# Gate and up products of a SwiGLU: six pairs of weight tiles done with seven half products of sums of blocks instead of eight

## What was changed

In each of the five SwiGLUs, pairs 2 to 7 of hidden tiles (tiles 4 to 15) no longer form two plain products for their gate, and, except in pair 4, for their up part. Two weight tiles by 1024 inputs and the activations by 512 tokens are seen as matrices of 2 by 2 blocks, and their product is made from seven block products instead of eight (a Winograd form of Strassen's method): eleven times in each SwiGLU, 55 times in all. A block product is 4 groups of three matmuls with 256 columns. The seven are, in order, A1, E3, B2, A12, C1, B22, C4. Their accumulators are copied from bank to bank by ScalarE (`b` after A1, `c` after B2), so that later block products add onto them. VectorE forms four sums of the weight blocks for each (`sums_of`), and sums of the activations' halves once in each SwiGLU (`halves_step`). For every hidden tile the factor `rs` of the up part moves to the addition onto `h`.

```diff
+SEVEN = {p: (up,) for p, up in ((2, True), (3, True), (4, False), (5, True), (6, True), (7, True))}
+PLAIN, OF_3, OF_24, OF_1 = range(4)
+A1, E3, B2, A12, C1, B22, C4 = range(7)
+W_B, W_C, W_E = (5, 2), (6, 7), (3, 4)
...
     def ffn(self, f, scale, gain):
...
+            if seven and i % 2 == 0:
+                if i == 2 * min(SEVEN):
+                    self.until(halves)
+                    self.pace = 0.0
+                    self.give_back()
+                    self.ready_banks()
+                self.seven_products(f, i, None)
+                for j in (i, i + 1):
+                    self.ffn_silu(f, j)
+            if seven and seven[0]:
+                if i % 2 == 0:
+                    self.seven_products(f, i, hid[i:i + 2])
+                continue
...
+    def seven_products(self, f, i, hid):
+        self.begin_product(None)
+        a = self.free[0]
+        for n in range(7):
+            self.half_product(n, a)
+            self.between(n, a, i, hid)
+            if n in (E3, A12, B22, C4):
+                if n == A12:
+                    self.made()
+                self.u += 1
+                self.split_ahead(n)
+            self.after(n, a, f, i, hid)
+        self.w += 1
+        if hid:
+            self.up_w = self.w - 1
+            for j in (i, i + 1):
+                self.ffn_low(f, j, hid[j - i])
...
 class Tensor(Program):
+    def ready_banks(self):
+        self.wait_ge(*k.rs_v.at(self.rs_n(), "rows"))
+        for b in W_B + W_C:
+            self.e.matmul(k.ps[b][:, 0:256], k.hn[0][0][:, 0:128], k.hn[0][0][:, 0:256], start=True, stop=True)
...
+    def half_product(self, n, a):
+        unit, at, b = ((0, 0, a), (1, 0, W_E[x]), (2, 0, W_B[x]), (0, 4, a), (3, 0, W_C[x]), (3, 4, W_B[x]), (2, 4, W_C[x]))[n]
+        self.wait_ge(k.w_hi, u0 + unit + 1)
+        self.wait_ge(k.w_lo, u0 + unit + 1)
...
+        elif n == B2:
+            self.wait_ge(*k.se_a.at(w, "b"))
+        elif n == C1:
+            self.wait_ge(*k.se_a.at(w, "c"))
+        elif n == C4:
+            self.wait_ge(*k.se_a.at(w, "s"))
...
 class Scalar(Program):
+    def between(self, n, a, i, hid):
+        if n == A1:
+            self.wait_ge(*k.se_p.at(w, "a1"))
+            self.e.activation(k.ps[W_B[x]][:, 0:256], k.ps[a][:, 0:256], ACT.Copy).then_inc(*k.se_a.up(w, "b"))
+        elif n == B2:
+            self.wait_ge(*k.se_p.at(w, "b2"))
+            self.e.activation(k.ps[W_C[x]][:, 0:256], k.ps[W_B[x]][:, 0:256], ACT.Copy).then_inc(*k.se_a.up(w, "c"))
+        elif n == A12:
+            self.e.activation(k.third[:, :], k.ps[W_E[x]][:, 0:256], ACT.Copy, scale=-1.0).then_inc(*k.se_a.up(w, "e"))
+        elif n == C1:
+            self.e.activation(to[:, 256:512], k.ps[W_C[x]][:, 0:256], ACT.Copy).then_inc(*k.se_a.up(w, "s"))
...
+    def ffn_silu(self, f, i):
+        self.wait_ge(*k.se_v.at(self.w - 1, "c2" if i % 2 else "c1"))
+        self.e.activation(g[:, :], g[:, :], ACT.Silu).then_inc(*k.ffn_s.up(NH * f + i, "silu"))
+
+    def ffn_low(self, f, i, hid):
+        self.wait_ge(*k.se_v.at(self.w - 1, "c2" if i % 2 else "c1"))
+        self.e.activation(hid[0][:, :], k.tmp(i % 2)[:, :], ACT.Copy).then_inc(*k.ffn_a.up(NH * f + i, "hi"))
...
 class Vector(Program):
     def split_unit(self, u):
+        if part == OF_3:
+            self.sums_of(u)
         self.wait_ge(k.w_hi, u + 1)
+        x = k.tmp(3) if part == OF_3 else raw
+        self.e.tensor_tensor(lo[:, 0:n], x[:, 0:n], hi[:, 0:n].bitcast(F), ALU.subtract).then_inc(k.w_lo, 1)
+
+    def sums_of(self, u):
+        e.tensor_tensor(k.tmp(3)[:, :], a11, a21, ALU.add).then_inc(*k.add_v.up(m, "s3"))
+        e.tensor_tensor(a21, a21, a22, ALU.add).then_inc(*k.add_v.up(m, "s1"))
+        self.wait_ge(*k.add_v.at(m, "s1"))
+        e.tensor_tensor(a11, a11, a21, ALU.add).then_inc(*k.add_v.up(m, "s2"))
+        self.wait_ge(*k.add_v.at(m, "s2"))
+        e.tensor_tensor(a12, a12, a11, ALU.add).then_inc(*k.add_v.up(m, "s4"))
+
+    def after(self, n, a, f, i, hid):
+        if n == A12:
+            self.wait_ge(k.unit_done, self.u)
+            if hid is None:
+                e.tensor_tensor(g0[:, 0:256], k.ps[a][:, 0:256], rs[:, 0:256], ALU.mult).then_inc(k.took, 1)
...
+            self.flush()
+        elif n == C1:
+            e.scalar_tensor_tensor(out=to[:, 256:512], ...).then_inc(*k.se_v.up(w, "c22"))
+        elif n == B22:
+            self.wait_ge(k.unit_done, self.u)
+            e.scalar_tensor_tensor(out=to[:, 0:256], ...).then_inc(*k.se_v.up(w, "c21"))
+            self.wait_ge(*k.se_v.at(w, "c21"))
+            if hid is None:
+                e.tensor_tensor(g1[:, :], g1[:, :], rs[:, :], ALU.mult).then_inc(*k.se_v.up(w, "c2"))
...
+            self.flush()
+        elif n == C4:
+            self.wait_ge(k.unit_done, self.u)
+            if hid is None:
+                e.tensor_tensor(g0[:, 256:512], k.ps[W_C[x]][:, 0:256], rs[:, 256:512], ALU.mult).then_inc(*k.se_v.up(w, "c1"))
...
+            self.flush()
...
     def add_h(self, i, scale, f=None):
+        if f is not None:
+            self.e.scalar_tensor_tensor(out=g[:, :], in0=b[:, :], scalar=scale, in1=k.rs[:, :],
+                                        op0=ALU.mult, op1=ALU.mult).then_inc(*k.ffn_h.up(8 * f + i, "rs"))
+            self.e.tensor_tensor(k.h[i][:, :], k.h[i][:, :], g[:, :], ALU.add).then_inc(k.took, 1)
```

More of the change, by code:

```diff
@@ L130, in __init__ @@
         self.units, self.marks = plan_units(ins)
+        self.loads, self.raw_of, self.spl_of = [], [], []
+        released = []
+        for u, (src, n, part) in enumerate(self.units):
+            if src is not None:
+                self.loads.append([src, n if part == PLAIN else 1024, u])
+            back = 1 if part == OF_24 else 0
+            self.raw_of.append(len(self.loads) - 1 - back)
+            self.loads[-1 - back][2] = u
+            self.spl_of.append(u if u < NSPL else self.spl_of[released[u - NSPL]])
+            if part in (OF_3, OF_1):
+                released.insert(u - 1, u)
+            else:
+                released.append(u)
         sem = lambda n: ctx.enter_context(nc.semaphore(n))
@@ L151, in __init__ @@
         self.o_v, self.o_p, self.out_a, self.out_v = steps("o_v", "gain got"), steps("o_p", "turn"), sem("out_a"), sem("out_v")
-        self.ffn_a, self.ffn_v = steps("ffn_a", "silu hi"), steps("ffn_v", "up lo")
+        self.ffn_s, self.ffn_a, self.ffn_v, self.ffn_h = (steps(n, x) for n, x in (("ffn_s", "silu"), ("ffn_a", "hi"), ("ffn_v", "lo"), ("ffn_h", "rs")))
+        self.add_v, self.se_p = steps("add_v", "s3 s1 s2 s4"), steps("se_p", "a1 b2 c1")
+        self.se_a, self.se_v = steps("se_a", "b c e s"), steps("se_v", "c22 c21 c2 c1")
+        self.ft_v, self.ft_a = steps("ft_v", "d x t3 t2 l1 t4 l3 l2 l4"), steps("ft_a", "h1 h3 h2 h4")
         self.sp_a, self.sp_v = steps("sp_a", "abs exp ln inv"), steps("sp_v", "u m ratio rest out")
@@ L254, in slot, with half_raw, turned @@
         return self.placed[key]
+    def half_raw(self, u):
+        r = self.raw_of[u]
+        return self.raw[r % NRAW], self.raw_in[r % NRAW], 16 * (r // NRAW + 1)
+    def turned(self, n):
+        return self.slot(F_T[n], 2, R), self.slot(F_T[n] + 2, 2, R)
     def part(self, i, h):
@@ L319, in __init__ @@
         self.qk_took, self.v_took = {}, {}
+        self.w, self.up_w, self.adds = 0, None, 0
     def wait_ge(self, sem, value):
@@ L465, in add_h_all @@
             self.product(xs, ready)
-            self.add_h(i, scale)
+            self.add_h(i, scale, f)
             self.h_new(i, gain)
@@ L472, in ffn @@
         hid = [k.pair(2 * i, 2 * i + 1) for i in range(NH)]
+        self.f, halves = f, self.halves(f)
+        self.pace = F_PACE
         for i in range(NH):
+            seven = SEVEN.get(i // 2)
             if f == 0 and i == 0:
@@ L477, in ffn @@
                 self.ffn_up(f, i, hid[i])
+                self.work.append(halves)
                 continue
[L479 to L482, removed]
+            if seven and i % 2 == 0:
[7 more added lines that the diff above has]
+                    self.ffn_silu(f, j)
@@ L483, in ffn @@
+            if seven and seven[0]:
+                if i % 2 == 0:
+                    self.seven_products(f, i, hid[i:i + 2])
+                continue
+            if not seven:
+                self.product_h()
+                if i == 0:
+                    self.norm_ready()
+                    self.work.append(halves)
+                self.ffn_gate(f, i)
             self.product_h()
             self.ffn_up(f, i, hid[i])
-        self.add_h_all(hid, lambda i: (k.ffn_a.at(NH * f + i, "hi"), k.ffn_v.at(NH * f + i, "lo")), scale, gain)
+        self.banks_back()
@@ new lines, in ffn, with halves @@
+        self.add_h_all(hid, lambda i: (k.ffn_a.at(NH * f + i, "hi"), k.ffn_v.at(NH * f + i, "lo")), scale, gain, f)
+    def halves(self, f):
+        for n in range(9):
+            self.halves_step(f, n)
+            yield
+    def seven_products(self, f, i, hid):
```

(301 more changed lines are left out.)

22 lines of the change are left out of this document (11 added, 11 removed).

## What the kernel has to compute

```python
def _swiglu(x, w_gate, w_up, w_down):
    hid = jax.nn.silu(jnp.einsum('bsd,df->bsf', x, w_gate)) * jnp.einsum('bsd,df->bsf', x, w_up)
    return jnp.einsum('bsf,fd->bsd', hid, w_down)

for l in range(DEPTH):                      # DEPTH = 2
    h = h + 0.5 * _swiglu(_rmsnorm(h, ffn1_norm[l]), ffn1_w_gate[l], ffn1_w_up[l], ffn1_w_down[l])
    h = h + _hybrid_mixer(_rmsnorm(h, mix_norm[l]), w_in[l], ...)
    h = h + 0.5 * _swiglu(_rmsnorm(h, ffn2_norm[l]), ffn2_w_gate[l], ffn2_w_up[l], ffn2_w_down[l])
...                                         # a third block, whose SwiGLU uses w_ffn_in_2, w_ffn_out_2
```

## Where the time went without the edit

| what | value |
| --- | --- |
| median of 3 executions | 3306.19 us (3305.55 to 3307.79) |
| profiled execution: time / span | 3308.55 us / 3306.8 us |
| busy: PE / PEld / DVE / ACT / POOL | 3235.3 / 2648.8 / 1749.6 / 1253.2 / 50.0 us |
| same, share of the span | 98% / 80% / 53% / 38% / 2% |
| chain that ended last | PE 85%, DVE 7%, ACT 5%, issue 2%, the rest 2% |
| mean granted TensorE clock | 0.993 |

### Its profile

The page is one execution under the profiler, slowest core; times in us unless marked ns, Lnnn a source line. Parts: engine busy times, 40 slices in busy tenths (PEclk is TensorE's granted clock), DMA queues, the critical chain, the costliest instruction groups (busy, mean ns, idle before and its releaser), DMA issues.

```text
span 3306.8 us, 38503 instructions
## 1 busy us (share of the span) xinstructions
PE 3235.3 (98%) x15134; PEld 2648.8 (80%) x15134; DVE 1749.6 (53%) x2556; ACT 1253.2 (38%) x1766; POOL 50.0 (2%) x98
## 2 busy tenths in 40 slices
PE   8999999999999999999999999999999999999998
PEld 7888876688888888887668888888888888888887
DVE  4443464765443444336565644447666677454433
ACT  4222334443222322223554422336455476332222
POOL 0000000000000000000000000000000000000000
PEclk9999999999999999999999999999999999999999
DMA  4333322113333333332211333323322333333331
GB/s 152 96 94 95 99 80 67 39 43 113 97 93 95 100 96 97 94 96 92 69 46 26 117 96 95 98 89 112 96 83 81 92 93 104 104 95 97 100 90 65
DMA packets 110082, 296.48 MB, mean 90 GB/s; under 512 B 23520, under 2 KB 34784, under 8 KB 109904
## 3 DMA queue, kind: packets, MB, share of 16 engines
q1 hardware_dynamic: 91696, 278.70, 27.8%
q0 software_dynamic: 4000, 12.70, 1.4%
q10 hardware_dynamic: 14208, 2.63, 0.4%
HBM read 291.03 MB, written 2.95 MB: 89 GB/s over the span
## 4 chain that ended last, share of the span: by engine, by line
PE 85%; DVE 7%; ACT 5%; issue 2%; ACTq 1%; DMA 1%; DVEq 0%; SPq 0%
PE ps L797 26%; PE ps L799 25%; PE ps L798 25%; PE ps L806 2%; ACT wh L1372 2%; DVE mf L2137 1%; DVE wl L1950 1%; ACT L1363 1%; PE ps L1262 1%; PE ps L1142 1%; PE ps L1109 1%; ACTq L1662 0%; PE ps L811 0%; PE ps L1268 0%; PE ps L1258 0%
## 5 line engine op out<-in xcount | busy, mean ns | idle before, releaser
L1372 ACT ACTIVATE wh<-raw 128x1024 fp32r<-128x1024 f32 (+3 forms) x581 | 566.5, 976 | 1614.4 <-PE ps L799 1580.1
L797 PE MATMUL ps<-hnh,wh 128*128 128x512 f32 x2712 | 1074.7, 396 | 4.3 <-DVE wl L1950 1.7
L798 PE MATMUL ps<-hnl,wh 128*128 128x512 f32 x2712 | 1058.0, 390 | 0.0
L799 PE MATMUL ps<-hnh,wl 128*128 128x512 f32 x2712 | 1057.9, 390 | 0.0
L1950 DVE TENSOR_TENSOR wl<-raw,wh 128x1024 fp32r<-128x1024 f32 (+3 forms) x581 | 652.0, 1122 | 586.8 <-ACT wh L1372 584.2
L797 PEld LDWEIGHTS ps<-hnh,wh 128*128 128x128 f32 x2712 | 510.8, 188 | 127.6 <-issue 25.4
L799 PEld LDWEIGHTS ps<-hnh,wl 128*128 128x128 f32 x2712 | 510.4, 188 | 108.0
L798 PEld LDWEIGHTS ps<-hnl,wh 128*128 128x128 f32 x2712 | 511.0, 188 | 104.0 <-issue 2.2
L797 PE MATMUL ps<-mr,wh 128*128 128x512 f32 x1300 | 509.2, 392 | 1.0 <-DVE mr L2449 0.5
L799 PE MATMUL ps<-mr,wl 128*128 128x512 f32 x1300 | 506.2, 389 | 0.0
L798 PE MATMUL ps<-mr,wh 128*128 128x512 f32 x1300 | 505.8, 389 | 0.0
(11 more groups left out here) (293 smaller groups left out, 2332.9 us busy)
## 6 DMA issues: line engine op xcount, KB each, us to landing
raw<-in_w_in SPq DMA_DIRECT2D x140, 512.0 KB, 3.5
raw<-in_ffn_w_gate SPq DMA_DIRECT2D x88, 512.0 KB, 3.5
raw<-in_ffn_w_up SPq DMA_DIRECT2D x88, 512.0 KB, 3.5
raw<-in_ffn_w_down SPq DMA_DIRECT2D x64, 512.0 KB, 3.5
raw<-in_w_ffn_in SPq DMA_DIRECT2D x44, 512.0 KB, 3.5
raw<-in_ffn_w_down SPq DMA_DIRECT2D x32, 384.0 KB, 3.1
raw<-in_w_out SPq DMA_DIRECT2D x32, 256.0 KB, 2.7
mf<-cs_rows POOLq DMA_DIRECT2D x32, 256.0 KB, 3.9
```

Of the source, the lines that this page charges most:

```text
L797: self.e.matmul(out, ah, bh, start=start, stop=False, skip_group_check=shared)
L798: self.e.matmul(out, ah, bl, start=False, stop=False, skip_group_check=shared)
L799: m = self.e.matmul(out, al, bh, start=False, stop=stop, skip_group_check=shared)
L1372: self.e.activation(k.spl[u % NSPL][0][:, 0:n], k.raw[u % NRAW][:, 0:n], ACT.Copy).then_inc(k.w_hi, 1)
```

## On the chip

The edit hardly moved the run time (+0.5%).

The changed kernel takes 3322.34 us (median of 4, 3321.88 to 3325.77) against 3305.87 us before (median of 4): slower by 16.5 us, ratio 1.005 with a 95% interval of 1.0038 to 1.0062. The profiled execution was timed at 3322.16 us and has a span of 3320.4 us; that of before had 3306.8 us.

The account below looks back on a forecast made before the run. The prediction took TensorE to never rest in the SwiGLUs, with added work on VectorE and ScalarE stalling it at B2. Saving, stalls, and entry and exit summed as 3306 - 44 + 50 + 3, about 3315 us, range 3285 to 3336.

Parts of the forecast that it names:

- The saving of 44 us: SwiGLU matmuls on TensorE: seven half products take 10.08 us against 10.88, 0.80 us less, 55 times, 44 us removed.
- The queue of VectorE: VectorE's work from the end of A12 through `c1`: 6.5 us, so `c1` ends at 12.4 us.
- The order on ScalarE: ScalarE runs the copy of A1 behind two SiLUs or high halves waiting for `c1`; SiLUs and copy take 1.5 us.
- The count: TensorE stalls in each product that follows another of its kind: nine in a SwiGLU, 45 in all.
- the size of one wait: TensorE at B2, due at 12.96 us but possible at 14.1: a stall of 1.1 us, 50 us in all.
- Entry and exit: Stage's entry and exit with four extra matmuls: 0.5 to 1 us for each SwiGLU, 2 to 5 us.
- The sum: Whole kernel: 3306 - 44 + 50 + 3, about 3315 us; chance of slower 0.48.
- The other side that was named: VectorE reaches `c1` 1.1 us earlier, no product stalls, about 3266 us; chance of faster 0.27.
- Two other causes: Stated for a follow-up, without chances: copy too slow for its 1.44 us, 3322 us; VectorE too full, 3300 us or more.

Follow-up runs that it names:

- E3: Not a follow-up run: the second of the seven half products in the changed kernel, the one that covers ScalarE's bank-to-bank copy; 1.44 us.

## Review

### Why the prediction of a slower kernel was right, and where it was too small

**The main cause.** The seven half products do save TensorE's time, but each of them that follows another costs TensorE 1.22 us at the wait for ScalarE's copy of A1's accumulator, onto which B2 adds, and it saves only 0.80 us. The wait comes from two orders of work that meet. On VectorE, the four sums of weight blocks and two splits for the next product stand ahead of `c1`, the last eviction; on ScalarE, the copy stands behind two SiLUs (or high halves) that wait for `c1`. With the copy put ahead of them the kernel took 3266.8 us instead of 3322.3; with `c1` put ahead of one 1024-wide split on VectorE it took 3272.9 us. In both, the 45 waits on the copy (44.4 us in the list of TensorE's waits) are gone from that list; with `c1` moved, 0.09 us was still lost at each of the 45 places.

**The saving of 44 us was right.** The prediction took 10.88 us for two plain products and 84 steps of 0.12 us, 10.08 us, for seven half products. Both hold in the changed kernel's trace. One eighth of 10.88 us would be 1.36 us; the rest is lost because two matmuls of 256 columns take 0.24 us where one of 512 takes 0.227 us. With the gates alone done in this way, 30 products of which none follows another, the kernel was faster than before by 20.9 us, where 30 times 0.80 us are 24. The Trainium skill, "Perfetto Trace Analysis", Optimizing Tensor Performance, says that larger matmuls are more efficient than smaller ones where possible; the trace agrees, with 13 ns more for each cut.

**The queue of VectorE was counted right.** It was put at 6.5 us from the end of A12 to the end of `c1`; in the trace its first instruction starts at 83.36 us and `c1` ends at 89.90 us, 6.54 us. Seven of its ten hand-offs overlap by 0.08 or 0.09 us, as was counted; at the other three, where an instruction needs the result of the one just before it, there is a gap of 0.03 us. The 256-wide operations, which no row of before had, were estimated at 0.42 us and take 0.42 us. The Trainium skill, "VectorE: DVE Perf Modes", in the section on the errata of trn2, gives (N + 151) / 0.96 ns for a float32 addition of two tensors, measured at 512 and 2048 columns, with 691 ns at 512; the trace agrees, with 0.69 us for the first of the four sums. An estimate by the same formula is 0.424 us at 256 columns; the trace agrees, with 0.42 us, though these operations are not such additions: most read PSUM.

**The order on ScalarE was read right.** The copy was expected to stand behind work that it doesn't depend on, and it did: A1 was done at about 89.1 us, the copy started at 90.99 us, right behind the two high halves. The Trainium skill, "TensorE: Matmul & The Clock Gate", Architectural detail, says that ScalarE's and VectorE's queues are strictly first in, first out; the trace agrees, with those 1.9 us.

**The count was right, the size of one wait too small.** Nine waits in a SwiGLU, 45 in all, are what the trace has. Each was put at 1.1 us and cost 1.22: the step into the wait's end is 1.15 us too long on average, and the step after it is 0.07 us too long as well, a term that the prediction left out. So the waits cost 55 us, not 50. Putting the copy first, which takes them away, gained 55.6 us.

**Entry and exit were at the upper end.** They were put at 2 to 5 us together, 3 in the sum. From the first gate eviction to the first eviction of the down products, the five SwiGLUs took 245.47, 248.83, 248.08, 248.84 and 248.09 us after the change, against 241.73 and four times 245.46 or 245.47 us before: 15.7 us longer. The waits less the saving make 11 us of it; 4.7 us are left, of which the four extra matmuls are 2.4 and a wait for an eviction before them in the first SwiGLU 0.9 us. About 1.4 us more are in the second and the fourth SwiGLU, where VectorE makes sums of the activations' halves ahead of a gate's eviction and TensorE waits for that eviction:

```profile
776.35 0.39 PE L903 MATMUL ps<-hnh,wl 128*128 128x512 f32 x1
777.19 0.50 PE L901 MATMUL ps<-hnh,wh 128*128 128x512 f32 x1 [0.45 <-DVE mf L2432]
777.52 0.39 PE L902 MATMUL ps<-hnl,wh 128*128 128x512 f32 x1
```

The prediction named no such wait. Outside these stretches the profiled execution was 2.1 us shorter than that of before, which had itself taken 2.4 us more than the median of its kernel; what differs there stays open. With the copy first and no waits, the same stretches together took 1184.9 us against 1223.6 us before: 38.7 us less, so that of a saving of 44 us about 5 us go to entry and exit there too.

**The sum.** 3306 - 44 + 50 + 3 gave 3315 us; with the measured sizes, 3306 - 44 + 55 + 5 gives 3322 us, as measured. That slower was the right side was close: had the wait been put 0.2 us shorter, the sum would have come out even with the kernel before. It held because no time in the queue was off by as much as 0.1 us, the estimated 0.42 us included. The other side that was named, no waits and 3266 us, is what the kernel took once the copy stood first: 3266.8 us.

**What fell.** Two other causes were open before the runs. The copy from bank to bank could have been too slow for the 1.44 us of the half product that covers it: it isn't, since with the copy first TensorE no longer waited for it. VectorE could have had too much to do in the stage: it hasn't, since TensorE, with the copy first, ran without a gap (40.00 of 40 us) while VectorE was busy for 36.15 us of them.

### What to carry to other kernels

Where an engine's small piece of work now gates TensorE, look at what stands ahead of it in that engine's program, and at what that in turn waits for: 0.37 us of copying cost 1.22 us because of where it stood. The fix took away no work: putting a short instruction ahead of longer ones, on either of two engines, turned 16.5 us lost into 33 to 39 us gained. An algorithm with an eighth fewer operations is worth what its smaller instructions leave of that eighth, here 0.80 of 1.36 us.

### What the runs showed of the hardware that was not expected

At these waits TensorE lost more than the wait itself. At all 45 places the matmul that ended the wait was followed by the next one after 0.19 to 0.20 us instead of 0.12 us, whether it had come 1.15 us late (changed kernel) or 0.01 to 0.02 us late (with `c1` moved forward on VectorE). With the copy moved ahead on ScalarE no such long step is left there. After the 512-wide matmul at 777.19 us of the changed kernel, which also ended a wait, the step was 0.33 us instead of 0.227 us. Over 45 products, 0.01 and 0.08 us make 4 us, as much as the spans of the two mended kernels differ by. What TensorE does in this time no run shows.
